# A hybrid decoder layer: gate projection in wide blocks, three places of eight with seven products instead of two

**Trace summary.** The page is one execution under the profiler, slowest core; times in us unless marked ns, Lnnn a source line. Parts: engine busy times, 40 slices in busy tenths (PEclk is TensorE's granted clock), DMA queues, the critical chain, the costliest instruction groups (busy, mean ns, idle before and its releaser), DMA issues.

```text
span 1621.0 us, 19990 instructions
## 1 busy us (share of the span) xinstructions
PE 1614.0 (100%) x7406; PEld 1341.8 (83%) x7406; DVE 1182.3 (73%) x1301; ACT 872.5 (54%) x1025; POOL 4.8 (0%) x13
## 2 busy tenths in 40 slices
PE   9999999999999999999999999999999999999998
PEld 8888888888888888888888888888888888888887
DVE  5877767555477777766665678887788787887877
ACT  6855444443455555544345566655665466556663
POOL 0000000000000000000000000000000000000000
PEclk9999999999999999999999999999999999999999
DMA  9766565555665666676556656566565656666654
GB/s 327 278 189 186 165 194 156 157 169 163 176 180 183 206 196 191 192 265 197 185 189 191 208 186 194 179 209 197 191 198 183 212 179 196 202 202 192 192 189 149
DMA packets 150134, 315.91 MB, mean 195 GB/s; under 512 B 9120, under 2 KB 9760, under 8 KB 149280
## 3 DMA queue, kind: packets, MB, share of 16 engines
q1 hardware_dynamic: 150048, 314.72, 61.6%
HBM read 312.59 MB, written 2.10 MB: 194 GB/s over the span
## 4 chain that ended last, share of the span: by engine, by line
PE 94%; DMA 2%; DVE 1%; ACT 1%; issue 1%; SPq 0%; DVEq 0%; ACTq 0%
PE bank L1996 42%; PE bank L1809 36%; PE bank L2099 9%; PE bank L2017 3%; DMA raw<-in_w_mem_kv 2%; PE bank L1828 2%; DVE wlo L1120 1%; ACT whi L647 1%; PE bank L1843 1%; PE bank L1948 0%; PE bank L1870 0%; PE bank L1910 0%; PE bank L1969 0%; DVE sm L1181 0%; DVE junk L1180 0%
## 5 line engine op out<-in xcount | busy, mean ns | idle before, releaser
L1120 DVE TENSOR_TENSOR wlo<-raw,whi 128x1024 fp32r<-128x1024 f32 x490 | 594.6, 1225 | 323.4 <-ACT whi L647 319.8
L647 ACT ACTIVATE whi<-raw 128x1024 fp32r<-128x1024 f32 x490 | 515.0, 1058 | 518.2 <-PE bank L1809 252.0
L1809 PE MATMUL bank<-whi,lhs_a 128*128 128x512 f32 x1280 | 397.3, 392 | 0.0
L1996 PE MATMUL bank<-whi,lhs_a 128*128 128x512 f32 x1248 | 385.3, 390 | 0.0
L1809 PEld LDWEIGHTS bank<-whi,lhs_a 128*128 128x128 f32 x1280 | 238.0, 188 | 47.7
L1996 PEld LDWEIGHTS bank<-whi,lhs_a 128*128 128x128 f32 x1248 | 233.8, 188 | 48.2
L1809 PE MATMUL bank<-wlo,lhs_a 128*128 128x512 f32 x640 | 249.5, 390 | 0.0
L1996 PE MATMUL bank<-wlo,lhs_a 128*128 128x512 f32 x624 | 243.1, 390 | 0.0
L1996 PE MATMUL bank<-whi,lhs_b 128*128 128x512 f32 x768 | 237.5, 391 | 0.0
L1996 PEld LDWEIGHTS bank<-whi,lhs_b 128*128 128x128 f32 x768 | 143.6, 188 | 29.4
L1996 PE MATMUL bank<-wlo,lhs_b 128*128 128x512 f32 x384 | 149.6, 390 | 0.0
(11 more groups left out here) (257 smaller groups left out, 1629.3 us busy)
## 6 DMA issues: line engine op xcount, KB each, us to landing
raw<-in_w_in SPq DMA_DIRECT2D x208, 512.0 KB, 3.8
raw<-in_w_up SPq DMA_DIRECT2D x96, 512.0 KB, 3.8
raw<-in_w_down SPq DMA_DIRECT2D x96, 512.0 KB, 4.5
raw<-in_w_out SPq DMA_DIRECT2D x32, 512.0 KB, 4.2
raw_f<-in_w_up SPq DMA_DIRECT2D x16, 1024.0 KB, 4.9
raw_f<-in_w_down SPq DMA_DIRECT2D x16, 1024.0 KB, 5.0
raw<-in_w_mem_kv SPq DMA_DIRECT2D x30, 512.0 KB, 6.3
raw<-in_w_conv_out SPq DMA_DIRECT2D x16, 512.0 KB, 4.6
```

The source lines that it names most:

```text
L647: act.activation(whi[n % RING], raw[slot], ACT.Copy).then_inc(hi_ready, 1)
L1120: dve.tensor_tensor(wlo[n % RING], raw[plain(n) % RING], whi[n % RING].bitcast(F32), ALU.subtract).then_inc(lo_ready, 1)
L1809: last = pe.matmul(dst, lhs[:, part, k + kk, s], w[:, kk, :], start=(k + kk == 0 and i == 0), stop=(k + kk == tiles - 1 and i == 2))
L1996: last = pe.matmul(bank[2 * side + tok], lhs[:, part, PK * k + kk, P * tok:P * (tok + 1)], w[:, kk, :], start=(at + kk == 0 and i == 0), s ...
```

**Starting point.**

- Time, median of 3 runs: 1623.67 us (1623.13 to 1623.91)
- Profiled execution, span: 1621.0 us, 19990 instructions
- PE (matmuls) busy: 1614.0 us, 100% of the span
- PEld (weight loads) busy: 1341.8 us, 83%
- DVE (VectorE) busy: 1182.3 us, 73%
- ACT (ScalarE) busy: 872.5 us, 54%
- Chain that ended last: PE 94%, DMA 2%, DVE 1%, ACT 1%, issue 1%
- Granted TensorE clock: nine tenths or more in all 40 slices; mean 1.000
- HBM traffic: 312.59 MB read, 194 GB/s over the span

**Task.**

```python
h = _rms(x, norm1_g)
proj = h @ w_in
...
gate_logit = proj[..., o:o + N_BRANCHES * D_MODEL]
...
g = jax.nn.sigmoid(gate_logit).reshape(b, s, N_BRANCHES, D_MODEL)
merged = g[:, :, 0] * o_conv + g[:, :, 1] * o_fox + g[:, :, 2] * o_mem
```

**Change tried.** The places with seven products become 1, 4 and 6, and there are three of them. The third set of token-side sums gets a buffer of its own (`gs_third`), and the space set aside for the descriptors of software-driven DMA falls to 2048 bytes. At such a place ScalarE makes the high part of the raw blocks first and those of the sums after; VectorE likewise makes the low part of the raw blocks ahead of those of the sums; TensorE does C12, C11 and P1 first and waits for the sums only then. The hand-written orders follow: ScalarE has the three activations of place 1 ahead of the first block's emptying, or of the sigmoids; VectorE has one bank sum behind each piece of place 0, then the sums of place 1; the three combining steps stand together behind place 7. The token-side sums' loops run over three places, so their third turn falls at pieces 45 to 49.

```diff
-GATE_FAST = (2, 5)
+GATE_FAST = (1, 4, 6)
+SCRATCH = 2048
...
+def gate_before(jb, at):
+
+    return max(gate_piece(b, a) for b in range(jb + 1) for a in GATE_FAST if (b, a) < (jb, at))
...
-            gs_parts = for_gates("gs_parts", [P, 2, len(GATE_FAST), 4, P], F32R)
+            gs_two = for_gates("gs_parts", [P, 2, len(GATE_FAST) - 1, 4, P], F32R)
...
+        gs_third = sb("gs_third", [P, 2, 4, P], F32R)
+        gs_parts = [gs_two[:, :, 0], gs_two[:, :, 1], gs_third[:]]
...
             def gate_sums_hi(jb, at):
 
                 f, n = gate_index(jb, at), gate_piece(jb, at)
-                if f:
-                    before = gate_piece(*((jb, GATE_FAST[0]) if at == GATE_FAST[1] else (jb - 1, GATE_FAST[1])))
-                    act.wait_ge(piece_used, before + 2)
-                for h in range(2):
-                    act.wait_ge(gt_made, 3 * f + 1 + 2 * h)
-                    act.activation(gt_hi[:, 2 * h:2 * h + 2, :], gt_raw[h], ACT.Copy).then_inc(gt_hi_ready, 1)
                 for u in range(2):
                     act.wait_ge(landed[(n + u) % RING], 16 * ((n + u) // RING + 1))
                 act.wait_ge(piece_used, n + 2 - RING)
                 r = n % RING
                 src, dst = [w[:, r:r + 2, :].rearrange("p r n -> p (r n)")[:, COLS:] for w in (raw_all, whi_all)]
                 act.activation(dst, src, ACT.Copy).then_inc(hi_ready, 2)
+                if f:
+                    act.wait_ge(piece_used, gate_before(jb, at) + 2)
+                for h in range(2):
+                    act.wait_ge(gt_made, 3 * f + 1 + 2 * h)
+                    act.activation(gt_hi[:, 2 * h:2 * h + 2, :], gt_raw[h], ACT.Copy).then_inc(gt_hi_ready, 1)
...
             for jb in range(GATE_BLOCKS):
                 gate_upper(0, jb)
-                gate_upper(1, jb, (0,))
+                gate_sums_hi(jb, 1)
                 if jb == 0:
                     b = B_GATE + STRAIGHT - 1
                     empty(b, by_token(gates, b - B_GATE), r_x, ACT.Sigmoid)
+                    for side in range(2):
+                        conv_events(gate_piece(0, 1) + side)
                 else:
                     sigmoids(jb - 1, 0)
-                gate_upper(1, jb, (1,))
-                if jb:
                     sigmoids(jb - 1, 1)
-                gate_sums_hi(jb, 2)
+                gate_upper(2, jb)
                 gate_upper(3, jb)
-                gate_upper(4, jb)
-                gate_sums_hi(jb, 5)
-                gate_upper(6, jb)
-                act.wait_ge(gate_fast_made, 3 * (gate_index(jb, 5)) + 1)
+                gate_sums_hi(jb, 4)
+                gate_upper(5, jb)
+                gate_sums_hi(jb, 6)
+                gate_upper(7, jb)
+                act.wait_ge(gate_fast_made, 3 * (gate_index(jb, 6)) + 1)
                 act.activation(gate_half(jb, 1)[:, 1, :], bank[P1], ACT.Copy).then_inc(gate_p1, 1)
-                gate_upper(7, jb)
...
             def gate_sums_lo(jb, at):
 
                 f, n = gate_index(jb, at), gate_piece(jb, at)
+                dve.wait_ge(hi_ready, n + 2)
+                r = n % RING
+                src, hi, lo = [w[:, r:r + 2, :].rearrange("p r n -> p (r n)")[:, COLS:]
+                               for w in (raw_all, whi_all, wlo_all)]
+                dve.tensor_tensor(lo, src, hi.bitcast(F32), ALU.subtract).then_inc(lo_ready, 2)
                 for h, dst in enumerate((gt_lo_a, gt_lo_b)):
...
             for jb in range(GATE_BLOCKS):
-                gate_lower(0, jb)
+                gate_lower(0, jb, (0,))
                 if jb:
                     gate_sum(jb - 1, 0)
-                gate_lower(1, jb, (0,))
+                gate_lower(0, jb, (1,))
                 if jb:
                     gate_sum(jb - 1, 1)
-                gate_lower(1, jb, (1,))
-                gate_sums(jb, 2)
-                gate_sums_lo(jb, 2)
+                gate_sums(jb, 1)
+                gate_sums_lo(jb, 1)
+                if jb == 0:
+                    for side in range(2):
+                        conv_events(gate_piece(0, 1) + side)
+                gate_lower(2, jb)
                 gate_lower(3, jb)
-                gate_lower(4, jb)
-                gate_sums(jb, 5)
-                gate_sums_lo(jb, 5)
-                gate_lower(6, jb)
-                gate_combine(jb, 0)
-                gate_combine(jb, 1)
-                gate_lower(7, jb, (0,))
-                gate_combine(jb, 2)
-                gate_lower(7, jb, (1,))
+                gate_sums(jb, 4)
+                gate_sums_lo(jb, 4)
+                gate_lower(5, jb)
+                gate_sums(jb, 6)
+                gate_sums_lo(jb, 6)
+                gate_lower(7, jb)
+                for part in range(3):
+                    gate_combine(jb, part)
...
                 pe.wait_ge(gs_lo_ready, len(GATE_FAST))
-                pe.wait_ge(gt_lo_ready, 2 * f + 2)
-                product(C21, a22, t4)
                 pe.wait_ge(lo_ready, n + 2)
                 product(C12, s4, b22)
                 product(C11, a12, b21)
...
                 product(P1, a11, b11).then_inc(gate_fast_made, 1)
+                pe.wait_ge(gt_lo_ready, 2 * f + 2)
+                product(C21, a22, t4)
                 product(P6, s2, t2).then_inc(gate_fast_made, 1)
...
-    nc = bacc.Bacc("TRN2", target_bir_lowering=False, num_devices=1)
+    nc = bacc.Bacc("TRN2", target_bir_lowering=False, num_devices=1, dynamic_dma_scratch_size=SCRATCH)
```

More of the change, by code:

```diff
@@ L319, in for_gates @@
                 return gates_only.enter_context(nc.sbuf_tensor(name, shape, dt))
-            gs_parts = for_gates("gs_parts", [P, 2, len(GATE_FAST), 4, P], F32R)
+            gs_two = for_gates("gs_parts", [P, 2, len(GATE_FAST) - 1, 4, P], F32R)
             gt_hi = for_gates("gt_hi", [P, 4, COLS], F32R)
         with ExitStack() as gates_only:
-            gates_only.enter_context(nc.sbuf_tensor("gs_parts_again", [P, 2, len(GATE_FAST), 4, P], F32R))
+            gates_only.enter_context(nc.sbuf_tensor("gs_parts_again", [P, 2, len(GATE_FAST) - 1, 4, P], F32R))
             ga_raw = gates_only.enter_context(nc.sbuf_tensor("ga_raw", [P, 4, P], F32))
@@ L769, in _ @@
                         act.wait_ge(gs_made, 4 * (u + 1))
-                        act.activation(gs_parts[:, 0, u], gs_raw[:], ACT.Copy).then_inc(gs_hi_ready, 1)
+                        act.activation(gs_parts[u][:, 0], gs_raw[:], ACT.Copy).then_inc(gs_hi_ready, 1)
                 if n in (40, 41):
@@ L1336, in _ @@
                         dve.wait_ge(gs_hi_ready, u + 1)
-                        dve.tensor_tensor(gs_parts[:, 1, u], gs_raw[:], gs_parts[:, 0, u].bitcast(F32),
+                        dve.tensor_tensor(gs_parts[u][:, 1], gs_raw[:], gs_parts[u][:, 0].bitcast(F32),
                                           ALU.subtract).then_inc(gs_lo_ready, 1)
@@ L1434, in gate_sums @@
                 if f:
-                    before = gate_piece(*((jb, GATE_FAST[0]) if at == GATE_FAST[1] else (jb - 1, GATE_FAST[1])))
-                    dve.wait_ge(piece_used, before + 2)
+                    dve.wait_ge(piece_used, gate_before(jb, at) + 2)
                 dve.tensor_tensor(gt_raw[0], b[:, 1:3, :], b[:, 0:1, :].to_broadcast([P, 2, COLS]),
@@ L1453, in gate_sums_lo @@
                                       ALU.subtract).then_inc(gt_lo_ready, 1)
[L1454 to L1458, removed]
             def gate_combine(jb, part):
@@ L2010, in gate_group @@
                 a22 = [lhs_a[:, part, PK * at + 1, 0:P] for part in range(2)]
-                s1, s2, s3, s4 = [[gs_parts[:, part, u, c, :] for part in range(2)]
+                s1, s2, s3, s4 = [[gs_parts[u][:, part, c, :] for part in range(2)]
                                   for c in (S_1, S_2, S_3, S_4)]
```

**Outcome.** About level: a run takes 0.21% more time than it did.

The changed kernel takes 1625.9 us (median of 12 runs, 1624.84 to 1629.08) beside 1623.16 us before, +2.74 us, where +1.53 was forecast. By the medians that is 0.17%; the ratio, which goes by all runs and not by the two medians, is 1.0021 (95% interval 1.0013 to 1.0029). A repeat of it beside another 32 runs of before gave 1627.07 against 1623.13, 1.0024 (1.0014 to 1.0033). So it is a little slower, by about what this measurement can tell from no change.

The account below looks back on a forecast made before the run. TensorE was taken to bound the kernel, its gate stage one unbroken run of matmuls. -3.40 + 2.25 + 2.68 = +1.53 us on the execution of 1621.0, with 2.67 carried over, gave 1625.2 us, range 1622.4 to 1627.0.

Parts of the forecast that it names:

- The saving of 3.40 us: Gate stage: one more place with seven products, 3 matmuls (0.68 us) fewer in each of five blocks, -3.40 us.
- ScalarE's gap, +2.25: First wide block: TensorE's second piece waits for ScalarE's emptying, now behind place 1's three activations, +2.25 us.
- the middle: TensorE's restart after a wait: 0.04 us at least, 0.34 at most, taken as 0.19.
- VectorE's four waits, +2.68: Place 1 of the four later blocks: VectorE's raw low half and sums come late, 0.67 us a block, +2.68 us.
- Places 4 and 6, the combining, the token side, scratch and buffer, 0: Gate stage and before: all in time, 0.48 us to spare at place 6; smaller scratch and extra buffer only move addresses; 0.
- the clock: Rival, first wide block: the gap drops TensorE to 1.2 GHz, one piece adding 2.7 us, 1627.9 us; chance 0.03.
- or if TensorE waits at place 6 or after the stage: Sign of being wrong: TensorE waiting at place 6 or behind the gate stage, where no waits were forecast.
- The likeliest class, within 0.2%: Whole kernel: time within 0.2% of before, chance 0.87, against 0.04 for faster and 0.09 for slower.

Follow-up runs that it names:

- both mends: Changed kernel with ScalarE's emptying ahead of place 1's activations and VectorE's first sums pass ahead of the previous block's second bank sum: 1621.17 us, ratio 0.9987 to before.
- the kernel whose clock stayed: Changed kernel with 75 warm-up matmuls of 102 columns instead of 60 of 128: 1624.93 us, stage 212.35 us.

**Why the prediction was right, and what it left out.**

**The saving of 3.40 us** is there in full: 3.06 us in the stage with both mends, and 0.32 at places 1 that still wait.

**ScalarE's gap, +2.25.** 497.02 - 495.05 = 1.97 us to the restart and 0.31 for it (from the kernel whose clock stayed), 2.28 in all. The 0.31 is by the chain, like the 0.30 in the earlier trace rows; 0.16 of it is no loss, since the chain sets the end of an unbroken run that much behind the next start in PE's timeline (499.71 and 499.55 for place 1). The prediction took its 494.15 from the timeline, and there a restart costs 0.04 + 2.87 - 2.72 = 0.19 us: the middle, which it had taken without a reason for the middle. Here it had luck.

**VectorE's four waits, +2.68.** 2.72 us, and step by step as worked out. The first of the four, by the timelines of VectorE and PE:

```profile
541.41 1.75 DVE L1459 TENSOR_TENSOR wlo<-raw,whi 128x1536 fp32r<-128x1536 f32 x1
544.21 1.22 DVE L1463 TENSOR_TENSOR gt_lo_b<-gt_raw_b,gt_hi 128x1024 fp32r<-128x1024 f32 x1
```

```profile
537.48 0.61 PE L2004 MATMUL bank<-whi,lhs_a 128*128 128x512 f32 x2
...
543.31 0.70 PE L2025 MATMUL bank<-whi,gs_parts 128*128 128x512 f32 x2 [0.22 <-DVE wlo L1459]
...
545.48 0.73 PE L2025 MATMUL bank<-gt_hi,lhs_a 128*128 128x512 f32 x2
...
548.34 0.62 PE L2004 MATMUL bank<-whi,lhs_a 128*128 128x512 f32 x2
```

B is 537.48 here. The raw low half ends at 543.16, B + 5.68, and the second low half of sums at 545.43, B + 7.95; B + 5.68 and B + 7.96 had been worked out. Place 1 starts 0.39 us late (B + 5.83 instead of B + 5.44) and place 2 0.66 us late, so 0.27 are lost inside place 1: about 0.4 and 0.2 had been forecast.

**Places 4 and 6, the combining, the token side, scratch and buffer, 0:** no wait shows at any of them, and the addresses alone changed nothing.

**What failed first is the clock.** It was a rival with 0.03 and 2.7 us for a piece. The step that failed is the chance: "in the stage TensorE never idled, and here a gap of 2.25 us opens" was read as nothing known, and nothing known as unlikely. Three traces of four with this gap show the fall, at 1.55 to 1.58 us each (4.58 and 4.61 instead of 3.03). The rule of the Trainium skill (TensorE: Matmul & The Clock Gate, Part 1), that the throttled clock is the default and activity holds it off, was on the side of the fall; these traces agree with it: 0.50 behind 1.98 us of idling in three of four and behind 3.12 us, 1.00 where the gap was 1.04 us or filled.

**What was missing is a term: the length of TensorE's program.** The sum stopped at the gate stage and took the rest of the kernel as it was. It named the sign of this error itself ("or if TensorE waits at place 6 or after the stage"), and the sign came: 0.7 us of waiting at L2107 in the MLP. With 25 instructions fewer on TensorE, the fetches of its program stand otherwise against the loads of the MLP. In 14 traces the fetch nearest to that 1 MB load starts between 2.3 us before it is asked for and 0.13 us after (seven traces, quarter 153.25 to 153.30 us), or 1.05 to 2.8 us after, when its data are under way (seven traces, 154.11 to 155.24 us). The first seven are those with 59 packets of q8 on their page, the others have 58. Both directions were brought about by warm-up matmuls alone. The earlier trace rows gave landing times as medians; a median does not show one load in a tight place.

**Sum as measured**, for an execution with the fall: -3.40 + 2.28 + 2.72 + 1.55 = +3.15 in the stage (traced: 3.16, 3.22), and about +1.0 in the MLP, +4.2; without the fall +2.6. The medians of +2.74 and +3.94 lie between. The forecast of 1625.2 us came within 0.7 us of the first of them because its main terms were right, each within 0.04 us, and low because of two that were not in the sum. That the time stayed inside the range up to 1627.0 is in part luck: the range was drawn without these two, and the repeat's 1627.07 is just above it. The likeliest class, within 0.2%, held for the medians (0.17%), not for the ratio over all runs (0.21%), and not for the repeat (0.24%).

**What to carry to other kernels.**

A product removed from a bound engine pays only if each engine that prepares the next place still gets it done: here two orders written out by hand, ScalarE's emptying and VectorE's bank sum, took back the whole saving, and with both mended all but 0.32 us of it was there. A new gap on a TensorE that was busy throughout the stage is to be charged twice, once for the wait (2.28 us here) and once, with a real chance, for a stretch at half clock behind it (1.55 us). And when a change adds or removes instructions on the bound engine, look in the later stages, however untouched, for a load with no slack and a q8 packet beside it: some cheap instructions at the start can move the fetch away.

**What was not expected of the hardware.**

One fetch of 16 KB, 0.96 us long when nothing is in its way, kept a 1 MB load from landing for 1 to 2 us (6.07 to 7.20 us instead of 5.06) when it fell among its packets, though it is 1.6% of the load's bytes; the fetch itself then took up to 2.30 us. Why so small a packet costs that much, and why 30 instructions moved it by 3.2 us in one pair of kernels and by 0.9 and 1.9 us in two others, stays open; two traces of before alone differ by 1.8 us. So does what else decides, at the same idle time, whether TensorE's clock falls: the gap's place in time or the chip, as far as these runs go.
